# Recurrence gates of a two-block model: plain fp32 products replaced by three fp32r products on split operands

## The diff under test

The gate weights and the convolution output are split as all other operands are. ScalarE writes the high parts: of `xc` in two halves of 128 x 1024 at m = 2 and 3 of its QK2 loop, and of `rg_w` in four parts of 128 x 1024 at m = 5, 6, 7 and 9, each time behind the `split_hi` of that turn. VectorE subtracts to get the low parts: both halves of `xc`, the parts 0 to 2 of `rg_w`, then the rotary operations of the queries, then part 3, then those of the keys. The low part of `rg_w` is written over `rg_w` itself; the other parts lie in `late_hl`, `extra_hl` and over two tiles of `held`, so that no memory is added. On TensorE each fp32 matmul of the RG stage becomes a `matmul3`.

```diff
+RG_SPLIT = (5, 6, 7, 9)
...
-        held = sb("held", [P, len(HELD), 1024])
+        with nc.sbuf_tensor("held", [P, len(HELD), 1024], F32) as held:
+            pass
+        xc_lo = sb("xc_lo", [P, 8, SEQ], F32R)
+        sb("held_upper", [P, 2048])
...
+        rg_hi = late_hl[:].rearrange("p a b c n -> p (a b c n)").rearrange("p (d n) -> p d n", d=4)
+        rg_lo = yT[:].rearrange("p a c n -> p (a c n)").rearrange("p (d n) -> p d n", d=4)
+        xc_hi = extra_hl[:].rearrange("p a c n -> p (a c n)").rearrange("p (m n) -> p m n", m=8)
...
+                if m in (2, 3):
+                    ms = slice(4 * (m - 2), 4 * (m - 1))
+                    act.wait_ge(conv_step, 12 * (m - 1))
+                    act.activation(xc_hi[:, ms], xc[:, ms, :], ACT.Identity).then_inc(xc_hi_done, 1)
+                if m in RG_SPLIT:
+                    part = RG_SPLIT.index(m)
+                    act.wait_ge(rgw_ld, 16)
+                    act.activation(rg_hi[:, part], rg_w[:, part, :], ACT.Identity).then_inc(rg_hi_done, 1)
...
+            for half in range(2):
+                ms = slice(4 * half, 4 * half + 4)
+                dve.wait_ge(xc_hi_done, half + 1)
+                dve.tensor_tensor(xc_lo[:, ms], xc[:, ms, :], xc_hi[:, ms].bitcast(F32),
+                                  ALU.subtract).then_inc(xc_lo_done, 1)
+
+            def recurrence_lo(part):
+                dve.wait_ge(rg_hi_done, part + 1)
+                dve.tensor_tensor(rg_lo[:, part], rg_w[:, part, :], rg_hi[:, part].bitcast(F32),
+                                  ALU.subtract).then_inc(rg_lo_done, 1)
+
+            for part in range(3):
+                recurrence_lo(part)
             dve.wait_ge(cst_ld, 64)
             for n in range(2):
...
                 dve.tensor_tensor(rows, rows, swapped[n], ALU.add).then_inc(rope_done, 1)
+                if n == 0:
+                    recurrence_lo(3)
...
-            pe.wait_ge(conv_step, 24)
-            pe.wait_ge(rgw_ld, 16)
+            pe.wait_ge(xc_lo_done, 2)
             for kind in range(2):
                 for m in range(8):
                     f = F_RG + 8 * kind + m
                     g, jc = m // 2, m % 2
-                    w = rg_w[:, 2 * kind + g // 2, :]
+                    part = 2 * kind + g // 2
+                    pe.wait_ge(rg_lo_done, part + 1)
                     pe.wait_ge(proj_evac, f - 1)
                     for ic in range(2):
                         at = (g % 2 * 4 + ic * 2 + jc) * P
-                        i = pe.matmul(banks(f % 2)[:, 0:SEQ], w[:, at:at + P], xc[:, 2 * g + ic, :],
-                                      start=(ic == 0), stop=(ic == 1))
+                        i = matmul3(banks(f % 2)[:, 0:SEQ],
+                                    [rg_hi[:, part, at:at + P], rg_lo[:, part, at:at + P]],
+                                    [xc_hi[:, 2 * g + ic, :], xc_lo[:, 2 * g + ic, :]],
+                                    ic == 0, ic == 1)
                     i.then_inc(rg_done, 1)
```

More of the change, by code:

```diff
@@ L310, in build @@
             sem, ("qksq_done", "v1_done", "qkms", "qkroot", "qkinv_s", "qn_done"))
+        xc_hi_done, xc_lo_done, rg_hi_done, rg_lo_done = map(
+            sem, ("xc_hi_done", "xc_lo_done", "rg_hi_done", "rg_lo_done"))
         rg_done, proj_evac, gated_evac = map(sem, ("rg_done", "proj_evac", "gated_evac"))
```

## What the kernel has to compute

```python
xc = causal_depthwise_conv(x_lru, conv_w, conv_b)          # (1, 256, 1024)
def block_diag_linear(x, w, bias):                          # w: (4, 256, 256)
    xg = x.reshape(b, s, LRU_BLOCKS, LRU_BLOCK_WIDTH)
    return jnp.einsum("bsgi,gij->bsgj", xg, w).reshape(b, s, LRU_WIDTH) + bias
r = jax.nn.sigmoid(block_diag_linear(xc, w_a, b_a))
i = jax.nn.sigmoid(block_diag_linear(xc, w_i, b_i))
log_a = -LRU_C * r * jax.nn.softplus(-lam)
a = jnp.exp(log_a);  bx = jnp.sqrt(-jnp.expm1(2.0 * log_a)) * (i * xc)
h_t = a_t * h_{t-1} + bx_t
```

## Where the time went without the edit

| what | us |
|---|---|
| median of three runs | 1185.49 |
| the profiled execution, its own time | 1184.54 |
| its span, first to last instruction | 1182.4 |
| TensorE busy | 1055.1 (89%) |
| VectorE busy | 681.3 (58%) |
| GpSimd busy | 686.5 (58%) |
| ScalarE busy | 531.1 (45%) |

### Profiler output for the unedited kernel

One profiled execution on the slowest core, in us unless ns is written; L12 is line 12 of the kernel. 1 busy time (PEld: TensorE's weight loads), 2 busy tenths in 40 slices (PEclk: granted clock), 3 DMA queues, 4 the chain that ended last, 5 costly groups with the idle time before them and its releaser, 6 DMA issues.

```text
span 1182.4 us, 14710 instructions
## 1 busy us (share of the span) xinstructions
PE 1055.1 (89%) x4778; PEld 713.4 (60%) x4778; DVE 681.3 (58%) x1470; ACT 531.1 (45%) x1302; POOL 686.5 (58%) x431
## 2 busy tenths in 40 slices
PE   9997998889898877777777778999999999999998
PEld 7874544445454322322222224999999997888886
DVE  2576788877586576785674547423455553621323
ACT  6866434433422322323223225546666436544544
POOL 5834444444445434443333343885797986988885
PEclk9999999999999999999999999999999999999999
DMA  7779999999999999999999997773444554655552
GB/s 278 261 276 423 402 420 421 421 421 421 422 420 422 422 422 421 403 423 421 421 421 422 417 421 312 250 239 104 159 160 161 184 179 154 213 187 193 189 185 100
DMA packets 66530, 372.26 MB, mean 315 GB/s; under 512 B 7672, under 2 KB 8800, under 8 KB 33632
## 3 DMA queue, kind: packets, MB, share of 16 engines
q0 software_dynamic: 37152, 268.45, 54.9%
q1 hardware_dynamic: 26800, 97.02, 23.3%
q10 hardware_dynamic: 2512, 5.94, 1.5%
HBM read 369.80 MB, written 1.06 MB: 314 GB/s over the span
## 4 chain that ended last, share of the span: by engine, by line
PE 54%; DMA 30%; DVE 7%; ACT 4%; issue 3%; POOL 1%; DVEq 0%; ACTq 0%; POOLq 0%
DMA arena<-in_peer_uv,idx_all 30%; PE ps L2001 12%; PE ps L1688 10%; PE ps L1690 10%; PE ps L1689 10%; PE ps L1712 5%; DVE arena L1457 3%; PE ps L1713 3%; DVE arena L1589 1%; PE ps L2069 1%; ACT prob L814 1%; POOL arena L494 1%; ACT wts L808 1%; PE ps L1676 1%; ACT gel L801 1%
## 5 line engine op out<-in xcount | busy, mean ns | idle before, releaser
L2001 PE MATMUL ps<-arena,prob 128*128 128x512 f32 x1024 | 478.8, 614 | 114.6 <-ACT prob L814 114.5
L494 POOL DMA_INDIRECT arena<-in_peer_uv,idx_all x254 | 276.6, 1089 | 374.6 <-PE ps L2001 338.8
L2001 PEld LDWEIGHTS ps<-arena,prob 128*128 128x128 f32 x1024 | 189.3, 194 | 388.3 <-ACT prob L814 194.6
L1457 DVE CUSTOM_DVE_ANT_0 arena<-arena,xn 128x1024 f32<-128x1024 f32 x256 | 312.2, 1224 | 187.2 <-DMA arena<-in_peer_uv,idx_all 184.4
L478 POOL TENSOR_TENSOR w_hl<-ring,w_hl 128x1024 fp32r<-128x1024 f32 x144 | 363.3, 2538 | 86.2 <-ACT w_hl L592 82.9
L801 ACT ACTIVATE gel<-acts 128x2 f32<-128x2 f32 (+1 forms) x131 | 26.7, 204 | 402.6 <-DVE acts L1457 402.2
L592 ACT ACTIVATE w_hl<-ring 128x1024 fp32r<-128x1024 f32 x157 | 165.5, 1059 | 85.6 <-PE ps L1690 79.7
L1688 PE MATMUL ps<-xT,w_hl 128*128 128x256 f32 x568 | 163.4, 288 | 0.6 <-issue 0.6
L1690 PE MATMUL ps<-xT,w_hl 128*128 128x256 f32 x568 | 160.7, 283 | 0.0
L1689 PE MATMUL ps<-xT,w_hl 128*128 128x256 f32 x568 | 160.7, 283 | 0.0
L1688 PEld LDWEIGHTS ps<-xT,w_hl 128*128 128x128 f32 x568 | 108.9, 192 | 2.0 <-issue 1.4
(11 more groups left out here) (325 smaller groups left out, 1328.7 us busy)
## 6 DMA issues: line engine op xcount, KB each, us to landing
ring<-in_weights SPq DMA_DIRECT2D x174, 512.0 KB, 3.2
arena<-in_peer_uv,idx_all POOLq DMA_INDIRECT x254, 12.5
held<-in_weights SPq DMA_DIRECT2D x4, 512.0 KB, 6.5
arena<-in_rg_weights ACTq DMA_DIRECT2D x1, 2048.0 KB, 9.2
bias<-rel_scratch ACTq DMA_DIRECT2D x1, 1024.0 KB, 9.8
arena<-in_subkeys SPq DMA_DIRECT2D x1, 1024.0 KB, 5.4
out_x<-x ACTq DMA_DIRECT2D x4, 256.0 KB, 2.1
arena<-in_band SPq DMA_DIRECT2D x1, 768.0 KB, 7.3
```

The lines of the kernel that those rows point to most:

```text
L494: pool.indirect_dma_start(uv_slot(n), None, A["peer_uv"], bass.IndirectOffsetOnAxis(idx_all[:, h, c:c + 1], 0))\
L1457: dve.tensor_tensor_reduce(u, u, xn[:, c // TOPK, :], 1.0, 0.0, ALU.mult, ALU.add, acts[:, turn_cols(n, 1)]).then_inc(dots_done, 1)
L2001: j = pe.matmul(banks(2 + 2 * t + half), diag[:, n % GRING, :], uv_slot(n)[:, D + half * 512:D + (half + 1) * 512], start=(h == 0 and c % ...
```

## Forecast, written ahead of the run

TensorE was taken to bound the kernel, the other engines only having to be in time. -2.28 + 1.95 + 1.0 = +0.7 us gave 1186.2 us on the median's scale, range 1183.2 to 1188.2.

## On the chip

Change in run time: +0.24%.

Seven runs of the changed kernel gave 1188.49 us at the median (1185.33 to 1191.37), seven of the kernel before 1185.04 (1183.9 to 1187.15). The ratio is 1.0024, with an interval of 1.0013 to 1.0034: 2.8 us slower (the two medians lie 3.45 apart), a little over the 0.2% that a measurement can tell. On the 1185.49 of the prediction that is 1188.3, a tenth of a microsecond past the upper end of its range (1188.2) and 2 us above its likeliest case. Each "us less" or "us more" than before in this document is worked out from such a ratio, where no trace is named. The profiled execution of the changed kernel (1185.33, span 1183.5) is the fastest of its seven.

The account below looks back on a forecast made before the run.

Parts of the forecast that it names:

- likeliest case: Whole kernel: gate gain less the losses at GpSimd and the keys' rotation, +0.7 us, 1186.2 us; chance 0.48.
- What bounds the kernel: Windows around the change: TensorE is busy throughout, so a microsecond won or lost there reaches the end nearly whole.
- Gate products, -2.28: RG stage: 32 fp32 matmuls in 13.80 us become 96 fp32r ones at 0.120 us, 11.52 us; gain 2.28 us.
- I take nothing: Sigmoids in the RG stage: 1.39 us needed against 1.44 available, so no cost; at most 1.2 us in all.
- rival C: RG stage: the sigmoids bind it, two banks with 1.59 us a pair, +1.2 on the forecast, 1187.4; chance 0.08.
- C's own sign: RG stage in the changed profile: sigmoids without idle time would show that they bind the stage.
- High parts on ScalarE, nothing: QK2 loop: six writes of 1.05 us each lie within ScalarE's 1.55 us waits for the product; no cost.
- Low parts, +1.95: QK2 loop: VectorE's subtractions set GpSimd back 1.0 us each, weight 15 ready at 806.44 for 804.47; loss 1.95 us.
- rival B: Hand-over at 791: queries' rotation precedes weight 12, loss 3.1 us, 1187.3 in all, up to 1188.2; chance 0.30.
- 0.14 us decide: Hand-over at 791: weight 12 starts at 790.81, just before the queries' rotation at 790.95, so weight 12 goes first.
- Rotation of the keys, +1.0: Into G2: GpSimd's G2+3 comes just ahead of the third rotary operation, delaying G2 product 2; loss 1.0, 0 if rotation first.
- The rest, nothing: Semaphore waits on TensorE, moved buffers and the register of `held` cost nothing; later TensorE stages are carried along.

Follow-up runs that it names:

- four banks: The change with the sixteen gate outputs in four PSUM banks in turn in place of two: 1187.62 us, ratio 1.0014 to the kernel before.
- PSUM operand: The change with VectorE's six subtractions reading their second operand from a PSUM bank, so low parts are other numbers: 1184.3 us, ratio 0.9996 to the kernel before.
- change repeated: The changed kernel measured once more without an edit: 1187.64 us, ratio 1.0021 to the kernel before.
- splits alone: The change with high and low parts still made but the gates multiplied in plain fp32: 1188.69 us, ratio 1.0032 to the kernel before.
- both edits: The change with four PSUM banks for gate outputs and four stream weights' low parts made by VectorE: 1183.63 us, ratio 0.9982 to the kernel before.
- the fastest version: The change with four banks, four low parts on VectorE and the keys' swap DMAs issued earlier: 1182.79 us, ratio 0.9972; again 1182.99 us, 0.9976.

## Review

### Why the prediction was right or wrong

*What bounds the kernel: right.* TensorE is busy in all of the three windows after. What it loses ahead of the gates and in G2 reaches the scores undiminished.

*Gate products, -2.28: mis-sized; 0.97 was measured.* The rate was right: with four banks the 96 products take 11.69 us. The step that failed is "I take nothing" for the sigmoids: its 1.39 us stop at the end of the copy and leave out the way back to TensorE. In the rows below two copies end at 813.97 and 814.84, and the outputs that waited for their banks start at 814.17 and 814.99, 0.20 and 0.15 us later. With that the loop no longer fits: two outputs take 1.60 us (808.58 to 810.18) where 1.44 was counted, which is rival C's 1.59; it had a chance of 0.08. The start of output 2 shows it too, 0.20 us behind the matmul before where the pitch is 0.12. C's own sign, sigmoids without idle time, did not come: ScalarE is still idle 0.26 and 0.39 us ahead of its copies, so an engine with idle time can bind through a bank:

```profile
809.98 0.28 PE L1722 MATMUL ps<-extra_hl,yT 128*128 128x256 f32 x1
810.18 0.36 PE L1720 MATMUL ps<-extra_hl,late_hl 128*128 128x256 f32 x1
...
814.17 0.30 PE L1720 MATMUL ps<-extra_hl,late_hl 128*128 128x256 f32 x1
...
814.99 0.36 PE L1720 MATMUL ps<-extra_hl,late_hl 128*128 128x256 f32 x1
```

```profile
813.50 0.47 ACT L615 ACTIVATE arena<-ps,cols 128x256 f32<-128x256 f32 x1 [0.26 <-PE ps L1722]
814.37 0.47 ACT L615 ACTIVATE arena<-ps,cols 128x256 f32<-128x256 f32 x1 [0.39 <-PE ps L1722]
```

By the Trainium skill's four passes (FP8 and Floating Point Precision, TensorE Precision Notes) the gain would have been larger still; the traces do not agree, with 0.431 us for a plain product before and 0.122 (11.69 / 96) for an fp32r one. The Trainium skill gives the four passes there; that fp32r takes a single one is the prediction's reading.

*High parts on ScalarE, nothing: right.* They are all in the kernel with the PSUM operand, whose RG stage starts at 69.43.

*Low parts, +1.95: the mechanism and the price of 1.0 us were right, the likeliest order was not.* In the profiled execution the order was the forecast's, and 1.77 us were lost. In the three other traces with the splits and no relief (change repeated, splits alone, four banks) the rotation came ahead of weight 12, as in rival B, and the loss was 2.27, 2.72 and 3.23 us against B's 3.1. The step that failed is "0.14 us decide", taken as a reason for one side: both times move by more than that from run to run. In the four traces weight 12 could begin 52.3 to 53.3 us behind the X2 start, and the swap DMA landed at 51.2 to 53.1 (at 54.4 with the PSUM operand). B came in three of four, so its 0.30 was too small beside 0.48, and that the profiled execution had the forecast's order was luck.

*Rotation of the keys, +1.0: right in price, and a toss-up.* It was 0 in the profiled execution, 1.08 in the repeat and 1.39 with both edits. The forecast had GpSimd 0.2 us ahead because the gates were to be 2.28 us shorter; they were 0.97 shorter. In both traces of the change G2+3 was ready 14.5 us after the RG start, but the third rotary operation began 12.2 us after it in one and 14.6 in the other, because the swap DMA landed 7.7 and 10.0 us after it: its scatter of 2.4 us decides.

*The rest, nothing: wrong by some tenths.* From TensorE's last matmul to the end of the span before has 5.86 us; the change has 6.50 in both traces, as have splits alone, the PSUM operand and four banks, where the four output DMAs land 2.6 us after their issue at the median in place of 2.1. All other kernels, those with VectorE's low parts among them, have 5.9. From the transposes ahead of the MLP to the last matmul there are 181.9 us in some kernels and 182.3 in others (the change has 182.3); the difference lies in the first 128 matmuls of the MLP, 22.27 us before and 22.68 in the change. Both were alike in the two traces of the change and in the two of the fastest version; the other kernels have one trace each. So both seem to go with the program and not with an execution, but neither is explained by the edits, and their cause stays open. Semaphore waits on TensorE were put at nothing too; splits alone has the gates 0.25 us longer with them.

How the loss is put together shows best in the repeated trace: 2.27 - 0.97 + 1.08 in the stage, 0.4 in the MLP and 0.65 at the end make 3.4, and its end lies 447.97 - 444.60 = 3.37 us later behind the X2 start than before. That is one trace beside one; the two measurements of the change say 2.8 and 2.5 us. So about 2.4 us of the loss have a shown cause, and some 1.0 has none. The sign and the mechanism of the losses were in the prediction, as rivals B and C; its likeliest case held in one trace of two of the changed kernel, and there only because two errors cancelled (gates 1.3 too good, keys' rotation 1.0 too bad).

### What to carry to other kernels

Here cheaper matmuls that needed VectorE subtractions of two SBUF operands were paid for by GpSimd, whose operations waited for their turn. Count how far GpSimd is from being late before adding any, and try moving some of its work to VectorE, which did the same tile in half the time. When a product gets shorter, check its PSUM banks again: matmul, the start of the copy, the copy and the way back to the next matmul must fit into as many products as there are banks. Where two engines come to a shared turn within a few tenths of a microsecond, forecast both orders.

### What was not expected of the hardware

VectorE made a 128x1024 low part in 1.2 us where GpSimd takes 2.4, and moving four of them to the very port that was congested removed the whole delay (RG start 71.4 to 72.9 us behind the X2 start, then 69.4): as if the sum of the times for which the port is held were what counts. The order of the operations changed with it, so the two are not told apart. An idle time of 0.26 us or more before every copy did not mean that ScalarE kept up.
